# Softmax stages of a fused encoder block spread anew over the weight stream

### What is the reference?

```
h = rmsnorm(x, norm_gain)
proj = h @ w_in          # split into q_a k_a v_a z_a q_b k_b v_b z_b g_a g_b
att = softmax(q k^T / 8 + bias, masked) @ v          # for A and for B
u_a = (silu(z_a) * att_a) @ w_branch_a
u_b = (silu(z_b) * att_b) @ w_branch_b
mixed = sigmoid(g_a) * u_a + sigmoid(g_b) * u_b
out = rmsnorm(x + mixed @ w_out, final_gain)
```

### Which lines change?

The diff has five parts.

1. The exponential becomes a stage of its own (`a_exp`, `b_exp`; DVE's norm belongs to it). In a kv piece it stays at the position of the scores; in other segments it is attached one piece later. The rounding of `head_hi` becomes a stage `gated_hi` and follows `values` in the same way.
2. ACT issues the bias loads, behind its exponential, where SP did it before. ACT's `v_first` waits for `ext_stored`.
3. The stages are spread anew: blocks 0 to 2 of mixer B are scored in own 3 to 5 at position 4 and turned at position 7, their values in the kv piece behind; block 3 in kv (5, 0); `values` and `gated_lo` of mixer A move one position back, `k_split` to part 0; `own_turn` of z groups to the first half of a tile.
4. `U_BANKS` swaps two PSUM banks, so that branch block 3 and not 2 takes the one that waits for `kv_taken`; only `u_out` 0 and 1 and `mix_turn` 0 stay in the branch product, `mix_turn` 1 to 3 and `u_out` 2 and 3 stand at ticks 0 to 11 of the output product.
5. `ext_sb` moves into memory that is shared with other uses.

```diff
             if "_scores" in s[0]:
-                at[seg][pos].append((s[0][0] + "_norm", *s[1:]))
+                later = pos if seg[0] == "kv" else pos + 1
+                at[seg].setdefault(later, []).append((s[0][0] + "_exp", *s[1:]))
+            if s[0] == "values":
+                at[seg].setdefault(pos if seg[0] == "kv" else pos + 1, []).append(("gated_hi", *s[1:]))
...
     for m in range(EARLY_PAIRS):
         put(("own", m + 1), 0, ("kv_out", m))
         put(("kv", m + 1, 0), 0, ("own_out", m + 1))
-        if m == 3:
-            put(("kv", 4, 0), 0, *scores(B, 0))
-        put(("kv", m + 1, 0), 1, ("k_split", m))
-        if m == 3:
-            put(("kv", 4, 0), 2, ("b_turn", 0))
+        put(("kv", m + 1, 0), 0, ("k_split", m))
+        if GROUPS[m + 1][0] == "z":
+            put(("kv", m + 1, 0), 2, ("own_turn", m + 1))
+        if m > 1:
+            put(("kv", m + 1, 0), 3, ("values", B, m - 2))
+            put(("kv", m + 1, 1), 0, ("gated_lo", B, m - 2))
         put(("kv", m + 1, 0), 3, *scores(A, m, 0))
-        if m == 3:
-            put(("kv", 4, 1), 0, ("values", B, 0), ("gated_lo", B, 0))
         put(("kv", m + 1, 1), 1, ("a_turn", m, 0), *scores(A, m, 1))
-        put(("kv", m + 1, 1), 2, ("own_turn", m + 1))
-        put(("own", m + 2), 0, ("a_turn", m, 1))
-        put(("own", m + 2), 2, ("values", A, m))
-        put(("own", m + 2), 4, ("gated_lo", A, m))
+        if GROUPS[m + 1][0] == "q":
+            put(("kv", m + 1, 1), 2, ("own_turn", m + 1))
+        put(("own", m + 2), 1, ("a_turn", m, 1))
+        put(("own", m + 2), 3, ("values", A, m))
+        put(("own", m + 2), 5, ("gated_lo", A, m))
+        if m > 0:
+            put(("own", m + 2), 4, *scores(B, m - 1))
+            put(("own", m + 2), 7, ("b_turn", m - 1))
...
+    put(("kv", 5, 0), 3, ("values", B, 2))
+    put(("own", 6), 0, ("gated_lo", B, 2))
+    put(("kv", 5, 0), 3, *scores(B, 3))
+    put(("own", 6), 2, ("b_turn", 3))
+    put(("own", 6), 4, ("values", B, 3))
+    put(("own", 6), 5, ("gated_lo", B, 3))
+    put(("kv", 5, 1), 0, ("own_out", 6), *scores(A, 4, 0))
+    put(("kv", 5, 1), 1, ("own_turn", 6))
+    put(("kv", 5, 1), 3, ("a_turn", 4, 0))
+    put(("own", 7), 0, ("kv_out", 5), *scores(A, 4, 1))
+    put(("own", 7), 3, ("v_turn", 4))
+    put(("own", 7), 5, ("a_turn", 4, 1))
+    put(("kv", 6, 0), 0, ("own_out", 7), ("values", A, 4))
+    put(("kv", 6, 0), 1, ("gated_lo", A, 4), ("own_turn", 7), *scores(B, 4))
+    put(("kv", 6, 0), 3, ("b_turn", 4))
+    put(("own", 8), 1, ("values", B, 4), *scores(B, 5))
     put(("own", 8), 3, ("gated_lo", B, 4))
+    put(("own", 8), 5, ("b_turn", 5))
+    put(("kv", 6, 1), 0, ("own_out", 8), ("values", B, 5))
+    put(("kv", 6, 1), 1, ("gated_lo", B, 5), *scores(B, 6))
+    put(("kv", 6, 1), 3, ("b_turn", 6))
     put(("own", 9), 0, ("kv_out", 6))
+    put(("own", 9), 2, ("values", B, 6), *scores(B, 7))
+    put(("own", 9), 6, ("b_turn", 7))
+    put(("kv", 7, 0), 0, ("own_out", 9), ("values", B, 7))
+    put(("kv", 7, 0), 1, ("gated_lo", B, 7), ("k_split", 5))
     put(("kv", 7, 0), 3, *scores(A, 5, 0))
-    put(("own", 10), 1, ("a_turn", 5, 0), *scores(A, 5, 1))
-    put(("kv", 7, 1), 0, ("own_out", 10), ("a_turn", 5, 1))
+    put(("own", 10), 2, ("a_turn", 5, 0))
+    put(("kv", 7, 1), 0, ("own_out", 10), *scores(A, 5, 1))
+    put(("kv", 7, 1), 3, ("a_turn", 5, 1))
...
-    put(("own", 15), 1, ("a_turn", 7, 0), *scores(A, 7, 1))
+    put(("own", 15), 2, ("a_turn", 7, 0), *scores(A, 7, 1))
...
+    for r, done in enumerate(A_DONE[:2]):
+        branch[done] = branch.get(done, []) + [("u_out", r)]
+    branch[BRANCH_TICKS - 4] = branch.get(BRANCH_TICKS - 4, []) + [("mix_turn", 0)]
+    for t, s in ((0, ("mix_turn", 1)), (3, ("u_out", 2)), (6, ("mix_turn", 2)), (8, ("u_out", 3)), (11, ("mix_turn", 3))):
+        out.setdefault(t, []).append(s)
...
-        U_BANKS = (G_BANK, S_BANK, KV_BANK, S_BANK + 1)
+        U_BANKS = (G_BANK, S_BANK, S_BANK + 1, KV_BANK)
...
+        def load_bias(eng, near, mixer, m, loaded):
+
+            for a in range(2):
+                row = ext_rows[mixer, 2 * m + a]
+                shifted = bass.AP(row.tensor, row.offset, [[1, P], [1, NEAR]])
+                eng.dma_start(near[:, a], shifted).then_inc(loaded, 16)
...
-                for s in stages:
-                    if s[0] == "a_turn" and s[2] == 1 and s[1] < PAIRS - 1:
-                        sp.wait_ge(max_ready, a_use(s[1], 1) + 1)
-                        load_bias_a(s[1] + 1)
-                    if s[0] == "b_turn" and s[1] < PAIRS - 1:
-                        sp.wait_ge(max_ready, b_use(s[1]) + 1)
-                        load_bias_b(s[1] + 1)
...
+                    if a == 1 and m < PAIRS - 1:
+                        load_bias_a(act, m + 1)
...
+                    if m < PAIRS - 1:
+                        load_bias_b(act, m + 1)
```

More of the change, by code:

```diff
@@ L194, in stage_table @@
-    put(("kv", 5, 0), 1, ("k_split", 4))
-    put(("kv", 5, 0), 2, ("b_turn", 1), *scores(B, 2))
-    put(("kv", 5, 0), 3, ("own_turn", 5))
-    put(("own", 6), 0, ("values", B, 1))
-    put(("own", 6), 1, ("b_turn", 2))
-    put(("own", 6), 3, ("gated_lo", B, 1), ("values", B, 2))
-    put(("own", 6), 5, ("gated_lo", B, 2))
-    put(("kv", 5, 1), 0, ("own_out", 6), *scores(B, 3))
-    put(("kv", 5, 1), 2, ("b_turn", 3))
-    put(("kv", 5, 1), 3, *scores(A, 4, 0), ("own_turn", 6))
-    put(("own", 7), 0, ("values", B, 3), ("kv_out", 5))
@@ L205, in stage_table @@
-    put(("own", 7), 1, ("a_turn", 4, 0), *scores(A, 4, 1))
-    put(("own", 7), 2, ("gated_lo", B, 3))
-    put(("own", 7), 4, ("v_turn", 4))
-    put(("own", 7), 6, ("a_turn", 4, 1))
-    put(("kv", 6, 0), 0, ("own_out", 7), ("values", A, 4), *scores(B, 4))
-    put(("kv", 6, 0), 2, ("own_turn", 7))
-    put(("kv", 6, 0), 3, ("gated_lo", A, 4), ("b_turn", 4))
-    put(("own", 8), 1, ("values", B, 4))
+        if GROUPS[m + 1][0] == "q":
+            put(("kv", m + 1, 1), 2, ("own_turn", m + 1))
@@ new lines, in stage_table @@
+        put(("own", m + 2), 1, ("a_turn", m, 1))
[4 more added lines that the diff above has]
+            put(("own", m + 2), 7, ("b_turn", m - 1))
+    put(("own", 5), 0, ("kv_out", 4))
+    put(("kv", 5, 0), 0, ("own_out", 5), ("k_split", 4))
+    put(("kv", 5, 0), 2, ("own_turn", 5))
+    put(("kv", 5, 0), 3, ("values", B, 2))
+    put(("own", 6), 0, ("gated_lo", B, 2))
@@ L213, in stage_table @@
+    put(("kv", 6, 0), 1, ("gated_lo", A, 4), ("own_turn", 7), *scores(B, 4))
+    put(("kv", 6, 0), 3, ("b_turn", 4))
+    put(("own", 8), 1, ("values", B, 4), *scores(B, 5))
     put(("own", 8), 3, ("gated_lo", B, 4))
-    put(("own", 8), 5, *scores(B, 5))
-    put(("kv", 6, 1), 0, ("own_out", 8), ("b_turn", 5), *scores(B, 6))
-    put(("kv", 6, 1), 1, ("values", B, 5), ("gated_lo", B, 5))
-    put(("kv", 6, 1), 3, ("b_turn", 6), *scores(B, 7))
+    put(("own", 8), 5, ("b_turn", 5))
+    put(("kv", 6, 1), 0, ("own_out", 8), ("values", B, 5))
@@ L218, in stage_table @@
+    put(("kv", 6, 1), 1, ("gated_lo", B, 5), *scores(B, 6))
+    put(("kv", 6, 1), 3, ("b_turn", 6))
     put(("own", 9), 0, ("kv_out", 6))
-    put(("own", 9), 1, ("values", B, 6))
-    put(("own", 9), 2, ("gated_lo", B, 6))
-    put(("own", 9), 3, ("b_turn", 7))
-    put(("own", 9), 5, ("values", B, 7))
-    put(("own", 9), 6, ("gated_lo", B, 7))
-    put(("kv", 7, 0), 0, ("own_out", 9))
-    put(("kv", 7, 0), 1, ("k_split", 5))
+    put(("own", 9), 2, ("values", B, 6), *scores(B, 7))
+    put(("own", 9), 3, ("gated_lo", B, 6))
@@ L231, in stage_table @@
     put(("own", 11), 0, ("bb_out", 0))
-    put(("own", 11), 2, ("values", A, 5))
+    put(("own", 11), 3, ("values", A, 5))
     put(("own", 11), 4, ("gated_lo", A, 5))
@@ L239, in stage_table @@
     put(("kv", 9, 0), 3, *scores(A, 6, 0))
-    put(("kv", 9, 1), 0, ("bb_out", 2), ("a_turn", 6, 0), *scores(A, 6, 1))
+    put(("bb", 2), 3, ("a_turn", 6, 0))
+    put(("kv", 9, 1), 0, ("bb_out", 2), *scores(A, 6, 1))
     put(("kv", 9, 1), 3, ("a_turn", 6, 1))
     put(("own", 13), 0, ("kv_out", 9))
-    put(("own", 13), 2, ("v_turn", 6))
-    put(("own", 13), 4, ("values", A, 6))
-    put(("own", 13), 6, ("gated_lo", A, 6))
+    put(("own", 13), 3, ("v_turn", 6))
+    put(("own", 13), 6, ("values", A, 6))
+    put(("own", 13), 7, ("gated_lo", A, 6))
     put(("kv", 10, 0), 0, ("own_out", 13))
@@ L432, in build @@
         square_sum = sb("square_sum", [P, 2, CTX], where=here)
+        ext_sb = sb("ext_sb", [EXT_ROW[A] + HEADS, EXT], where=here)
         assert here[0] <= sig_end
@@ L439, in build @@
         assert here[0] <= land_end
-        ext_sb = sb("ext_sb", [EXT_ROW[A] + HEADS, EXT])
         here = [p_at]
@@ L615, in load_w, with tick @@
                     load_x(kt)
[L617 to L630 removed]
+            def tick(g):
                 first = g + LEAD + RAW + (LATE_RAW if g >= AT_BRANCH else 0)
@@ L1012, in run @@
                         act.wait_ge(rms_ready, 1)
```

(2 more changed lines are left out.)

55 lines of the change are left out of this document (22 added, 33 removed).

### What did one profiled run look like?

The page is one execution under the profiler, slowest core; times in us unless marked ns, Lnnn a source line. Parts: engine busy times, 40 slices in busy tenths (PEclk is TensorE's granted clock), DMA queues, the critical chain, the costliest instruction groups (busy, mean ns, idle before and its releaser), DMA issues.

```text
span 633.1 us, 8136 instructions; the slowest of 8 cores (627.7 to 633.1 us)
## 1 busy us (share of the span) xinstructions
PE 586.4 (93%) x3096; PEld 504.5 (80%) x3096; DVE 435.6 (69%) x553; ACT 370.0 (58%) x471; POOL 66.4 (10%) x54
## 2 busy tenths in 40 slices
PE   3999999999998989897899799999999999997994
PEld 2887889888898888776697587989888987886883
DVE  4997466757675767564856477674867557689995
ACT  5872325665556545654657376653746457666784
POOL 2762000001030100021020200100000000000012
PEclk9999999999999999798899699999999999999998
DMA  8985436739393856574578174786765668999992
GB/s 241 323 272 192 146 106 161 228 105 222 128 218 132 213 153 169 165 167 166 170 189 265 42 254 148 263 307 240 246 226 181 243 211 272 267 339 345 320 345 78
DMA packets 42391, 133.91 MB, mean 212 GB/s; under 512 B 5168, under 2 KB 9712, under 8 KB 42224
## 3 DMA queue, kind: packets, MB, share of 16 engines
q1 hardware_dynamic: 42352, 133.39, 67.8%
HBM read 132.27 MB, written 1.10 MB: 211 GB/s over the span
## 4 chain that ended last, share of the span: by engine, by line
PE 66%; DVE 13%; DMA 9%; ACT 7%; issue 4%; SPq 0%; POOL 0%; ACTq 0%; DVEq 0%
PE ps L754 20%; PE ps L698 13%; PE ps L699 13%; PE ps L700 13%; DVE w_lo L586 8%; DMA raw<-weights_in 7%; ACT w_hi L582 4%; PE ps L791 3%; PE ps L851 1%; DMA x_land<-x_t_in 1%; DMA bias_b<-ext_rows 1%; DVE k_cross L1239 1%; DVE probs L1262 1%; PE ps L858 1%; DVE kv_row L1234 1%
## 5 line engine op out<-in xcount | busy, mean ns | idle before, releaser
L586 DVE TENSOR_TENSOR w_lo<-raw,w_hi 128x1024 fp32r<-128x1024 f32 x205 | 256.7, 1275 | 92.7 <-ACT w_hi L582 89.3
L582 ACT ACTIVATE w_hi<-raw 128x1024 fp32r<-128x1024 f32 x205 | 211.5, 1055 | 116.8 <-PE ps L700 45.3
L698 PE MATMUL ps<-w_hi,x_hi 128*128 128x512 f32 x336 | 137.2, 408 | 16.3 <-DVE w_lo L586 16.3
L699 PE MATMUL ps<-w_lo,x_hi 128*128 128x512 f32 x336 | 134.1, 399 | 0.0
L700 PE MATMUL ps<-w_hi,x_lo 128*128 128x512 f32 x336 | 133.7, 398 | 0.0
L698 PEld LDWEIGHTS ps<-w_hi,x_hi 128*128 128x128 f32 x336 | 65.1, 194 | 32.9 <-issue 11.4
L754 PE MATMUL ps<-x_hi,w_hi 128*128 128x320 f32 x384 | 89.2, 314 | 0.0
L754 PE MATMUL ps<-x_hi,w_lo 128*128 128x320 f32 x384 | 88.6, 312 | 0.0
L754 PE MATMUL ps<-x_lo,w_hi 128*128 128x320 f32 x384 | 88.3, 311 | 0.0
L700 PEld LDWEIGHTS ps<-w_hi,x_lo 128*128 128x128 f32 x336 | 64.8, 193 | 14.5
L699 PEld LDWEIGHTS ps<-w_lo,x_hi 128*128 128x128 f32 x336 | 65.2, 194 | 12.1 <-issue 0.2
(11 more groups left out here) (145 smaller groups left out, 736.0 us busy)
## 6 DMA issues: line engine op xcount, KB each, us to landing
raw<-weights_in SPq DMA_DIRECT2D x205, 512.0 KB, 5.7
raw_late<-weights_in SPq DMA_DIRECT2D x23, 512.0 KB, 9.8
x_land<-x_t_in SPq DMA_DIRECT2D x16, 320.0 KB, 10.2
bias_a<-ext_rows SPq DMA_DIRECT2D x16, 128.0 KB, 6.4
bias_b<-ext_rows SPq DMA_DIRECT2D x16, 128.0 KB, 5.3
residual<-x_own_in SPq DMA_DIRECT2D x1, 1024.0 KB, 8.2
out<-y SPq DMA_DIRECT2D x4, 256.0 KB, 3.0
z_t<-final_gain_in SPq DMA_DIRECT2D x2, 256.0 KB, 6.9
```

What stands on the lines that cost most here:

```text
L582: nc.scalar.activation(w_hi[:, g % SPLIT], raw_piece(g), ACT.Copy).then_inc(hi_ready, 1)
L586: nc.vector.tensor_tensor(w_lo[:, g % SPLIT], raw_piece(g), w_hi[:, g % SPLIT].bitcast(F32), ALU.subtract).then_inc(lo_ready, 1)
L698: nc.tensor.matmul(out_ap, s_hi, m_hi, start=first, stop=False, skip_group_check=shared)
L699: nc.tensor.matmul(out_ap, s_hi, m_lo, start=False, stop=False, skip_group_check=shared)
```

### How fast was the old version?

| | us |
|---|---|
| time, median of 3 runs (lowest, highest) | 634.38 (632.96, 635.18) |
| time of the profiled execution | 634.87 |
| span of its slowest core (core 3) | 633.1 |
| spans of the eight cores | 627.7 to 633.1 |
| PE busy in core 3 | 586.4 (93%) |
| DVE busy | 435.6 (69%) |
| ACT busy | 370.0 (58%) |
| POOL busy | 66.4 (10%) |

### What happened to the run time?

The kernel now needs 4.2% less time.

The changed kernel takes 608.33 us (median of 4 runs, 606.50 to 609.69) against 634.78 (632.96 to 636.62): ratio 0.9581, 95% interval 0.9543 to 0.9620. The forecast was 606 with a range of 600 to 621. From here on, times of different chips are compared through their ratio to the kernel before, since each group of experiments had its own runs of it.

The account below looks back on a forecast made before the run. The prediction took PE, busy 93% of the span, as the bound, losing time to stands and half clock. Gains of 3.1 + 14.3 + 2.7 + 0 + 9.0 = 29.1 us from 634.87 gave 605.8, forecast as 606, range 600 to 621.

Parts of the forecast that it names:

- 110 to 215: Stretch from 110 to 215 us: of 4.0 us PE idle in a_scores waits, 3.1 gained and 0.9 left.
- only an own_turn fills part of it: Own 1: the a_scores wait does not move; an own_turn of 4 transposes fills part, about 1.2 us.
- 215 to 365: Stretch from 215 to 365 us: of 16.5 us PE idle, 14.3 gained and 2.2 left, in own 6, 8, 9.
- list of signs: Checks for the new trace, among them no b_turn wait over 1 us and a 1 to 2 us wait in own 6.
- The split: Softmax stages: DVE does the next w_lo during its 1.0 to 1.2 us wait for ACT.
- The bias: Before b_turn 6: ACT issuing the load removes the whole 4.71 us stand, at zero cost to ACT.
- 365 to 545: Stretch from 365 to 545 us: own 10 and own 15 stop losing 1.27 each; 3.0 less 0.3 is 2.7 gained.
- 545 to 625: Branch and output products, 545 to 625 us: no gain, as 512 KB weight transfers bound the phase; ends 0 and 3.6.
- what PE gains at 575 it waits for at 615: Last phase: PE time won at 575 us returns as waiting for weights at 615, so 0 gained.
- within 1 us: Sign: first branch-product matmul to PE's last takes as long as now within 1 us; over 2 us shorter means wrong.
- The clock: Half-clock intervals in 215 to 365: 10.7 us lost now, 1.7 still lost after, 9.0 gained; ends 5 and 10.7.
- 1 to 3 us for another core: Whole kernel: another core may be slowest after the change, costing 1 to 3 us; about as much gain offsets it.

Follow-up runs that it names:

- e4: Changed kernel with the split undone, exponential, norm and gated rounding back in the piece of their maximum and values: ratio 0.9703 to the kernel before.
- e1: Changed kernel with SP instead of ACT issuing the bias loads again: ratio 0.9738 to the kernel before.
- e2: Kernel before the change, with only the bias loads issued by ACT behind the exponential: ratio 0.9914 to the kernel before.
- e6: Kernel before the change, loading only half the columns of each output-product weight piece: ratio 0.9958 to the kernel before.
- e5: Changed kernel, loading only half the columns of each output-product weight piece: ratio 0.9504 to the kernel before.

### Why was the prediction right, and where it was not?

The mechanism and the size held in the main; the steps that missed erred both ways, and a part of the errors cancelled. Step by step:

- **110 to 215: 3.1 gained, 0.9 left.** Measured 1.5 left. All three waits of a_scores went, also the one in own 1's tile that was to stay: own_turn 1, moved ahead of it, took its place with 1.46 us. The step "only an own_turn fills part of it" overlooked that this transpose needs `tok` out of the same late chain.
- **215 to 365: 14.3 gained, 2.2 left.** Measured 5.0 left. The own groups 3 to 5 show no wait for w_lo, own 6 shows 0.66 at values of block 3 (0.5 forecast, 1 to 2 in the list of signs), own 8 none. Mis-sized by omission: own_turn 6 and 7 (1.13 and 1.55) were not on the list at all, a_turn of pair 4 costs 0.77, and b_turn 6 0.58. No b_turn over 1 us was to be left; in cores 0 and 7 one of 1.59 and 1.40 is.
- **The split.** Forecast as the thing that lets the chain "just fit". e4 confirms it and puts 8.6 us on it, up to 1.7 of them clock in four of the cores.
- **The bias.** Forecast: the 4.71 us go whole, the issues cost ACT nothing. In the slowest core 0.58 stay, and the maximum of block 6 waits for its bias no longer; both statements are shown (e1, e2, the ACTq row). The Trainium skill, "DMA: Bandwidth & Descriptors", section "Issuing engines are not separate DMA queues", says that issuing from several engines only saves the sequencer's time for the issue. The runs decide otherwise for this kernel: SP's queue waits for w_lo in program order, and leaving that order was worth 5.5 us by the ratio in the old schedule and 8.5 in the new one, where two issues take 0.8 to 0.9 us.
- **365 to 545: 2.7.** Measured 1.6: a_turn of pair 5 waits 1.08 us in its new place, the norm standing behind a table load.
- **545 to 625: 0, from DMA engines that are full.** The step "what PE gains at 575 it waits for at 615" held in the core it was read from: 75.0 us from the branch product to the end before, 74.3 in the changed kernel's slowest core. 3.7 us were won up to the middle of the output product (29.8 + 22.6 to 25.4 + 23.3) and 3.0 given back behind it (22.6 to 25.6). Two things in it were wrong. The phase was not bound by transfers before the change (e6); it became so by what PE gained (e5). And most cores had a half clock there that core 3 had not, so that in the median the phase is 2.1 us shorter: that is outside the "within 1 us" of the forecast and just past the 2 us that the prediction named as a sign of being wrong.
- **The clock: 9.0.** Half clock before 21.38 us busy, now 3.40: the 9.0 forecast, in the place that was forecast as to stretch but behind own_turn 7 rather than own 6 or own 8. The premise "if no stand over about 2 us is left, there is no half clock" failed: the one that is left followed a stand of 1.55 us. That 3.4 us had been set aside for such a case hit the size; it was not worked out from a cause.
- **Sum.** 2.5 + 11.5 + 1.6 + 0.7 + 9.0 = 25.3, and 0.6 from the start, where the first w_lo comes after 9.3 us instead of 9.9: 25.9; 634.87 - 25.9 = 609.0, the profiled execution took 608.8. The forecast of 605.8 erred by waits that it omitted, on own_turn and a_turn for the most part (0.6 + 2.8 + 1.1 = 4.5 us), and the other way by the last phase and the start (1.3 us). The added 1 to 3 us for another core and the hidden ends of matmuls, set against each other in the forecast, were not tested.

### What carries over to other kernels?

A load that waits for its place in another stream's issue order costs its place, not its transfer: read its issue time against the moment at which it could have been issued. A producer's lead in pieces is a budget: put what the engine must wait for (the exponential) a piece away from what it can do meanwhile, and list for every moved transpose or product which late chain it now meets. And before counting gaps that a change closes, look whether the transfers used them to run ahead.
